# Row broadcasts of the mLSTM heads in four row groups of the array, and the normaliser product in four column groups

## The chip, the cores and the metric

The kernel runs on one core of one Trainium2 chip, in one launch. The metric is the device time of a run in microseconds, given as the median of several runs. The engines named below are TensorE (PE in the profile; its weight loads are listed as PEld), VectorE (DVE), ScalarE (ACT), GpSimd (POOL) and SyncE (SP).

## The reference

One inference step of a four-layer trunk. Layers 0 and 3 mix tokens with a bidirectional mLSTM, layer 1 with gated linear attention, layer 2 with neighbourhood attention. All arithmetic is f32. There are 128 context tokens and 256 latent tokens; the mLSTM has four heads of 512 channels and two directions. The context starts from a state of zero, the latent tokens from a given state `C0, n0, m0`. For one direction and one chunk the reference computes:

```python
m_t = jnp.maximum(inter, jnp.max(dmat, axis=-1))
s = jnp.einsum('bhtd,bhsd->bhts', qc, kc) * jnp.exp(dmat - m_t[..., None])
w_inter = jnp.exp(inter - m_t)
num = jnp.einsum('bhts,bhsv->bhtv', s, vc) + w_inter[..., None] * jnp.einsum('bhtd,bhdv->bhtv', qc, C)
den = jnp.sum(s, axis=-1) + w_inter * jnp.einsum('bhtd,bhd->bht', qc, n)
h = num / jnp.maximum(jnp.abs(den), jnp.exp(-m_t))[..., None]
```

The change touches how `m_t` and `exp(-m_t)` come to all partitions, the product of the queries with `n`, and the sum `den`.

## The kernel before

Activations lie with channels on the partitions and tokens along the free dimension (`W` = 385 columns: 128 context tokens, one empty column, 256 latent tokens; `TC` = 384 without the gap). Each engine has one instruction stream, written out in program order, and waits on semaphores for the others. All weights go through a ring of two buffers filled by SyncE's queue. Two PSUM banks, `acc`, take turns for nearly every product, numbered as tiles: TensorE waits until the tile two before has been moved out. Six more banks are one tensor, `mix`.

An mLSTM layer projects (`xm`, `z`), makes the gates, and then runs its four heads one after another. At the layer's start VectorE's `prepare` folds the gate weights: it waits for the fold's transposed tiles and then multiplies TensorE's fold products one by one (L1446). `gate_rows` builds, for both directions, rows of `m_t` on partitions 0 to 3 and 32 to 35 of `r_m`; ScalarE writes their exponents into `r_fl`, a tensor of the same 64 partitions (L1184).

In `head`, TensorE's order is:

1. Row broadcasts: a column of `ident`, repeated 128 times, picks one row of `r_m` or `r_fl` and spreads it over 128 partitions; four matmuls over 64 partitions and 384 columns, into four banks of `mix`. ScalarE turns them into `wi` (`w_inter`) and `fl`.
2. The scores of keys and queries, into the first two banks of `mix`. They wait until the head's keys, queries and values, the last of them `ktok`, have been moved out by ScalarE.
3. The queries times `n0`: for both directions a sum over four channel blocks with a column of `vec` repeated 128 times as weights, so that all 128 rows of the tile are equal. VectorE multiplies it with `wi` into `rd` (L1528), then makes `pm` from exponents and scores (L1533, L1534).
4. The new states of direction 0 (four products with `kw`, which GpSimd makes from `ktok`), moved out by ScalarE and stored by GpSimd's queue.
5. In the first layer's heads, one piece of the next layer's modulation: `mod_part`, eight matmuls in four column groups of 32, each group adding into its own 32 partitions, whose four partial sums `quad` adds up afterwards (`quad[p, c]` is 1 where `p % 32 == c`).
6. The denominators, per direction: `ones` times `pm`. VectorE adds `rd`, takes the maximum of the value, its negative and `fl`, the reciprocal, and scales the queries to `qs` (L1539 to L1552).
7. The states of direction 1, the normaliser's new state, in the first layer another `mod_part`, and then the product of `qs` with the initial state `C0`, 32 matmuls, and the values.

`ones`, `ones_d` and `ones_h` are stored matrices of 128 x 128 equal numbers, used for sums over partitions here, in the norms and in the GLA layer.

Of the kernel before, what the change touches and what calls it, by code (L numbers as in the profile page):

```python
# [26 lines left out]
P = 128  # L27
D = 1024
# [95 lines left out]
def trunk(nc, i, o):  # L124

    with ExitStack() as ctx:
# [15 lines left out]
        ones = sb("ones", P)  # L142
        ones_d = sb("ones_d", P)
        ones_h = sb("ones_h", P)
# [28 lines left out]
        with ExitStack() as st:  # L173
            xm = sb("xm", AT_ * (W + 2), stack=st)
            xc = sb("xc", AT_ * W, stack=st)
            z = sb("z", AT_ * W, stack=st)
            aq = sb("aq", HT * W, stack=st)
            ak = sb("ak", HT * W, stack=st)
            vtok = sb("vtok", NT * ADH, stack=st)
            ktok = sb("ktok", ADH, stack=st)  # L180
            kw = [sb(f"kw{d}", ADH, stack=st) for d in range(2)]
            bd = sb("bd", 3 * HT * P, stack=st)
            qs = [sb(f"qs{d}", HT * NLAT, stack=st) for d in range(2)]
            cst = [sb(f"cst{s}", 2 * ADH, stack=st) for s in range(2)]
            pm = [sb(f"pm{d}", 640, stack=st) for d in range(2)]
            fl = [sb(f"fl{d}", TC, stack=st) for d in range(2)]
            rd = [sb(f"rd{d}", TC, stack=st) for d in range(2)]
            wi = [sb(f"wi{d}", NLAT, stack=st) for d in range(2)]
            mask_f = sb("mask_f", TC, stack=st)
            mask_b = sb("mask_b", TC, stack=st)  # L190
            mask4 = sb("mask4", 32, stack=st)
            wt4 = sb("wt4", 3 * 4 * AT_, stack=st)
            cols = sb("cols", 4 * 64, stack=st)
            r_ab = sb("r_ab", 2 * TC, rows=64, stack=st)
            r_m = sb("r_m", TC, rows=64, stack=st)
            r_fl = sb("r_fl", TC, rows=64, stack=st)

        r_a, r_b = r_ab[:, 0:TC], r_ab[:, TC:2 * TC]
        nst = r_ab[0:2, 0:ADH]
# [101 lines left out]
        cols_ready = sem("cols_ready")  # L301
        bcast_ready = sem("bcast_ready")
# [206 lines left out]
        def _(pe):  # L509
# [118 lines left out]
            def norm(l):  # L628

                ps = [bank(tile("norm", l, n)) for n in range(2)]  # L630
                for k in range(KD):
                    pe.wait_ge(sq_ready, KD * l + k + 1)
                    for n, (c0, c1) in enumerate(HALVES):
                        ins = mm(ps[n][:, 0:c1 - c0], ones_d[:, :], h3[:, k, c0:c1], k == 0, k == KD - 1)
                        if k == KD - 1:
                            ins.then_inc(acc_ready, 1)
# [49 lines left out]
            def head(l, h):  # L686
# [6 lines left out]
                for n in range(4):  # L693
                    d = n % 2
                    src = r_m if n < 2 else r_fl
                    ins = mm(mix[:, seg((2 + n) * 512, TC)],
                             ident[0:64, 32 * d + h:32 * d + h + 1].to_broadcast([64, P]), src[:, :], True, True)
# [13 lines left out]
                for d in range(2):  # L711
                    ins = group(ps[:, d * NLAT:(d + 1) * NLAT],
                                [(vec[:, seg(V_N0 + ((ia * 2 + d) * AH + h) * HT + k, 1)].to_broadcast([P, P]),
                                  aq3[:, k, LAT:W]) for k in range(HT)])
# [13 lines left out]
                for d in range(2):  # L728
# [3 lines left out]
                    mm(ps[:, 0:P], ones[:, :], pm[d][:, 0:P], True, True)  # L732
                    mm(ps[:, P:TC], ones[:, :], pm[d][:, P:TC], True, False)
                    mm(ps[:, P:TC], ones[:, :], pm[d][:, TC:640], False, True).then_inc(den_ready, 1)
# [23 lines left out]
            def head_mean(l, h):  # L758
                H = AH * A_BEFORE[l] + h
                ps = bank(headtile(l, h, N_MEAN))  # L760
                for k in range(HT):
                    pe.wait_ge(hs_moved, HT * H + k + 1)
                    ins = mm(ps[:, 0:W], ones_h[:, :], h3[:, k, :], k == 0, k == HT - 1)
                ins.then_inc(acc_ready, 1)

            def head_square(l, h):
                H = AH * A_BEFORE[l] + h
                ps = bank(sqtile(l, h))
                for k in range(HT):
                    pe.wait_ge(lnsq_ready, HT * H + k + 1)  # L770
                    ins = mm(ps[:, 0:W], ones_h[:, :], h3[:, HT + k, :], k == 0, k == HT - 1)
# [122 lines left out]
            def gla_rms(l, h):  # L894
                pe.wait_ge(osq_ready, h + 1)
                group(bank(rmstile(l, h))[:, 0:TC], [(ones[:, :], gsq[:, 2 * h + e, :]) for e in range(2)]
# [446 lines left out]
        def _(dve):  # L1343
# [11 lines left out]
            for t, x in ((vrow[:, :], 0.0), (rowp[:, :], 0.0), (eps[:, :], EPS), (ones[:, :], 1.0),  # L1355
                         (ones_d[:, :], 1.0 / D), (ones_h[:, :], 1.0 / ADH), (sc[:, :], 0.0),
# [61 lines left out]
            def prepare(l):  # L1418
# [19 lines left out]

                w5 = wt4.rearrange("p (m o f) -> p m f o", m=3, o=4)
# [71 lines left out]
            def head(l, h):  # L1511
# [15 lines left out]
                for d in range(2):  # L1527
                    ins = tt(rd[d][:, P:TC], wi[d][:, :], acc[t % 2][:, d * NLAT:(d + 1) * NLAT], ALU.mult)  # L1528
# [7 lines left out]
                for d in range(2):  # L1536
                    den = mix[:, seg((2 + d) * 512, TC)]
                    dve.wait_ge(den_ready, 2 * H + d + 1)
                    stt(fl[d][:, 0:P], den[:, 0:P], -1.0, fl[d][:, 0:P], ALU.mult, ALU.max)  # L1539
                    ins = tt(rd[d][:, P:TC], den[:, P:TC], rd[d][:, P:TC], ALU.add)  # L1540
                link(ins)
                for d in range(2):
                    ins = stt(fl[d][:, P:TC], rd[d][:, P:TC], -1.0, fl[d][:, P:TC], ALU.mult, ALU.max)
                link(ins)
                for d in range(2):
                    tt(rd[d][:, 0:P], mix[:, seg((2 + d) * 512, P)], fl[d][:, 0:P], ALU.max)
                    ins = tt(rd[d][:, P:TC], rd[d][:, P:TC], fl[d][:, P:TC], ALU.max)
# [370 lines left out]
```

## Time and profile before

| | us |
|---|---|
| median of 3 runs | 1812.33 (1811.25 to 1813.67) |
| span of the profiled execution, first to last instruction | 1805.2 |
| PE busy | 1629.5 (90%) |
| PEld busy | 1005.0 (56%) |
| DVE busy | 608.9 (34%) |
| ACT busy | 495.5 (27%) |
| POOL busy | 167.2 (9%) |

The profile gives the span of its execution and no other time of it; the median of the runs lies 7.1 us above the span. A matmul of f32 operands appears as two PE instructions, each with its own weight load. Instructions of one line, name and shape that follow each other are merged in the timeline, with their count. "PEclk" is the granted clock of TensorE as a share of its full speed. What stands in brackets behind an instruction is the time for which its engine had been idle before it and what ended that.

### The profile page before, as it was taken

To read this page: it belongs to the slowest core of one execution; us is meant where nothing else is said; L and a number is where in the kernel's file an instruction comes from. 1 tells how busy PE (TensorE), PEld (TensorE's weight loads), DVE (VectorE), ACT (ScalarE), POOL (GpSimd) and SP (SyncE) were. 2 spreads that over 40 slices of the span, in tenths; PEclk is the share of its full clock that TensorE was granted. 3 is DMA by queue.
4 is the path that set the end of the run, shared out by engine and by line. 5 is a ranking of instruction groups with operands and counts; after the bars stand their busy time and mean duration, and the time that the engine had idled before them with its cause. 6 is when DMAs were issued, how large, how long until landed. Compare 5 with 4: busy or idle time off the path is not lost.

```text
span 1805.2 us, 16418 instructions
## 1 busy us (share of the span) xinstructions
PE 1629.5 (90%) x6325; PEld 1005.0 (56%) x6325; DVE 608.9 (34%) x1020; ACT 495.5 (27%) x944; POOL 167.2 (9%) x158
## 2 busy tenths in 40 slices
PE   4898999999989899967889998789899988999898
PEld 2454545766665554556555545555455556666655
DVE  1432004346340202365420344541532024645410
ACT  2201234334420114342211213441102243344200
POOL 1000001101100000043035000001000000111000
PEclk9999998999999999988999999899899989999999
DMA  5325222243322321254048233343032212112221
GB/s 190 140 93 186 93 93 93 93 150 131 117 71 93 121 93 47 93 193 157 0 126 178 93 105 105 129 153 99 19 125 95 93 47 93 47 71 70 92 76 54
DMA packets 96692, 185.97 MB, mean 103 GB/s; under 512 B 4881, under 2 KB 21681, under 8 KB 96625
## 3 DMA queue, kind: packets, MB, share of 16 engines
q1 hardware_dynamic: 87368, 158.40, 25.6%
q0 software_dynamic: 8640, 26.46, 4.9%
q8 instruction: 48, 0.79, 0.2%
q10 hardware_dynamic: 616, 0.16, 0.1%
q14 instruction: 20, 0.16, 0.0%
HBM read 164.47 MB, written 20.54 MB: 102 GB/s over the span
## 4 chain that ended last, share of the span: by engine, by line
PE 83%; DVE 8%; ACT 4%; DMA 2%; issue 2%; SPq 1%; DVEq 0%; ACTq 0%
PE acc L517 67%; PE mix L517 15%; DMA ring<-in_w_mod 2%; DVE dx L1637 1%; DVE hT L1568 1%; DVE rd L1550 1%; PE acc L582 1%; DVE fqk L1673 1%; PE mix L944 1%; DMA cst<-in_c_k_g 1%; DVE mix L1386 1%; ACT cp L1311 0%; DVE rstd L1684 0%; DVE gat L1652 0%; ACT cpt L1317 0%
## 5 line engine op out<-in xcount | busy, mean ns | idle before, releaser
L517 PE MATMUL acc<-hT,ring 128*128 128x385 f32 x1664 | 548.7, 491 | 15.8 <-DVE hT L1393 14.4
L517 PEld LDWEIGHTS acc<-hT,ring 128*128 128x128 f32 x1664 | 317.8, 192 | 244.4 <-issue 22.8
L517 PE MATMUL acc<-z,ring 128*128 128x385 f32 x512 | 166.8, 487 | 2.8 <-ACT rstd L1016 1.8
L517 PEld LDWEIGHTS acc<-z,ring 128*128 128x128 f32 x512 | 96.6, 189 | 73.0 <-issue 5.1
L517 PE MATMUL mix<-qs,ring 128*128 128x256 f32 x512 | 115.9, 388 | 10.8 <-DVE qs L1552 10.8
L517 PEld LDWEIGHTS mix<-qs,ring 128*128 128x128 f32 x512 | 99.1, 195 | 32.4 <-issue 18.6
L1405 DVE SCALAR_TENSOR_TENSOR y<-acc,modv,y 128x128 f32 x64 | 23.4, 413 | 216.4 <-PE acc L517 216.4
L517 PE MATMUL acc<-ring,hT 128*128 128x512 f32 x192 | 84.4, 601 | 0.0
L517 PE MATMUL acc<-xc,bd 128*128 128x385 f32 x128 | 53.6, 539 | 16.0 <-DVE hT L1568 8.4
L517 PE MATMUL acc<-vtok,kw 128*128 128x512 f32 x128 | 61.9, 611 | 1.8 <-ACT cst L1016 1.8
L517 PEld LDWEIGHTS acc<-ring,hT 128*128 128x128 f32 x192 | 37.0, 193 | 47.3 <-issue 47.3
L1490 DVE SCALAR_TENSOR_TENSOR pm<-pm,fl 64x384 f32<-64x384 f32 x2 | 1.1, 551 | 179.0 <-ACT fl L1181 179.0
L1016 ACT ACTIVATE cst<-acc 128x512 f32<-128x512 f32 x64 | 38.0, 597 | 83.0 <-PE acc L517 76.0
L1156 ACT COPY xm<-acc 128x385 f32 x32 | 15.4, 480 | 163.3 <-PE acc L517 163.3
L1078 ACT ACTIVATE hT<-y x24 | 12.6, 525 | 169.6 <-DVE y L1405 169.2
L517 PE MATMUL acc<-ring,sc 128*32 128x512 f32 x384 | 51.2, 654 | 7.3 <-DMA ring<-in_w_mod 7.3
L1812 POOL TENSOR_SCALAR kw<-ktok,cols 128x512 f32<-128x512 f32 x16 | 34.4, 2153 | 244.4 <-ACT ktok L1016 234.0
L517 PE MATMUL acc<-hT,ones_h 128*128 128x385 f32 x128 | 44.7, 491 | 9.1 <-ACT hT L1151 9.1
L1568 DVE TENSOR_TENSOR hT<-hT,acc 128x385 f32<-128x385 f32 x32 | 15.6, 551 | 108.3 <-PE acc L517 108.3
L517 PE MATMUL acc<-gr,ring 128*128 128x385 f32 x128 | 44.6, 510 | 6.8 <-ACT rstd L1016 6.4
L1470 DVE TENSOR_SCALAR xc<-xm,vec x32 | 15.4, 481 | 104.7 <-ACT xm L1156 104.7
L1706 DVE RECIPROCAL cqr<-cqr 128x385 f32<-128x385 f32 x8 | 20.5, 2558 | 81.6 <-ACT cqr L1016 81.6
(299 smaller groups left out, 2108.0 us busy)
## 6 DMA issues: line engine op xcount, KB each, us to landing
ring<-in_w_mod SPq DMA_DIRECT2D x48, 1024.0 KB, 7.4
ring<-in_a_w_in SPq DMA_DIRECT2D x32, 1024.0 KB, 7.4
ring<-in_state_mlstm_C SPq DMA_DIRECT2D x16, 1024.0 KB, 7.7
out_new_C<-cst POOLq DMA_DIRECT2D x32, 512.0 KB, 3.3
ring<-in_a_w_out SPq DMA_DIRECT2D x16, 1024.0 KB, 7.8
ring<-in_c_w_in SPq DMA_DIRECT2D x16, 1024.0 KB, 7.5
ring<-in_b_w_in SPq DMA_DIRECT2D x12, 1024.0 KB, 6.4
ring<-in_b_w_out SPq DMA_DIRECT2D x4, 1024.0 KB, 6.3
```

Of the source, the lines that this page charges most:

```text
L517: return nc.tensor.matmul(out, lhsT=lhsT, rhs=rhs, start=start, stop=stop)
L582: ins = nc.tensor.transpose(out(ps), src, ident[0:src.shape[0], 0:src.shape[0]])
L944: ins = nc.tensor.transpose(mix[:, seg(4 * 512 + b * P, P)], cp[h % 2][:, b * P:(b + 1) * P], ident[:, :])
L1016: nc.scalar.activation(out, src(ready(n)), func, **kw_).then_inc(acc_moved[n % 2], 1)
L1386: link(nc.vector.reciprocal(inv, rstd[:, :]))
L1405: ins = stt(yc, ps[:, seg(c, n)], modv[:, bass.ds(it * 4 + (2 * (2 * KD + e) + r), 1)], yc, ALU.mult, ALU.add)
L1550: link(nc.vector.reciprocal(rd[d][:, :], rd[d][:, :]))
L1568: tt(h3[:, e, :], h3[:, e, :], acc[t % 2][:, 0:W], ALU.subtract).then_inc(cen_ready if e < HT - 1 else acc_moved[t % 2], 1)
L1637: ins = tt(dx[level % 2][:, d * BH * TC:d * BH * TC + tc].rearrange("p (b t) -> p b t", t=size), src, src[:, :, mid:mid + 1].to_broadcast( ...
L1673: tt(f, f, gq, ALU.mult).then_inc(lq_ready, 1)
L1706: link(nc.vector.reciprocal(r3[:, k, :], r3[:, k, :]))
L1812: nc.gpsimd.tensor_scalar(kw[d][:, :], ktok[:, :], cols[:, seg(192 + 32 * d + h, 1)], None, ALU.mult).then_inc(kw_ready, 1)
```

## The change

Three things change in the mLSTM heads, and one besides. `r_m` and `r_fl` become the lower and upper half of one tensor of 128 partitions, so that the four wanted rows lie in four different groups of 32 partitions, and each row broadcast is a matmul over one such group. The product with `n0` puts the four channel blocks into four column groups of the array: the weights of a block are 32 columns in which the two directions alternate, prepared once a layer in `n0q` by VectorE. What comes out are partial sums, block by block on 32 partitions each, even rows for one direction, odd rows for the other. VectorE multiplies the tile with each direction's `wi`, and an added matmul with `quad` as weights sums the right rows into the denominators, all in PSUM. VectorE's later steps then run over 384 columns at once. Besides, the three matrices of ones become single columns read with a stride of zero.

```diff
-        ones = sb("ones", P)
-        ones_d = sb("ones_d", P)
-        ones_h = sb("ones_h", P)
+        ones_1 = sb("ones_1", 1)
+        ones_d1 = sb("ones_d1", 1)
+        ones_h1 = sb("ones_h1", 1)
+        ones, ones_d, ones_h = (t.to_broadcast([P, P]) for t in (ones_1, ones_d1, ones_h1))
...
+            n0q = sb("n0q", AH * HT * 32, stack=st)
             r_ab = sb("r_ab", 2 * TC, rows=64, stack=st)
-            r_m = sb("r_m", TC, rows=64, stack=st)
-            r_fl = sb("r_fl", TC, rows=64, stack=st)
+            r_mf = sb("r_mf", TC, stack=st)
...
+        r_m, r_fl = r_mf[0:64, :], r_mf[64:P, :]
...
                 for n in range(4):
-                    d = n % 2
-                    src = r_m if n < 2 else r_fl
+                    r = slice(32 * n, 32 * n + 32)
                     ins = mm(mix[:, seg((2 + n) * 512, TC)],
-                             ident[0:64, 32 * d + h:32 * d + h + 1].to_broadcast([64, P]), src[:, :], True, True)
+                             ident[r, 32 * n + h:32 * n + h + 1].to_broadcast([32, P]), r_mf[r, :], True, True)
...
                 ps = bank(headtile(l, h, N_QN))
-                for d in range(2):
-                    ins = group(ps[:, d * NLAT:(d + 1) * NLAT],
-                                [(vec[:, seg(V_N0 + ((ia * 2 + d) * AH + h) * HT + k, 1)].to_broadcast([P, P]),
-                                  aq3[:, k, LAT:W]) for k in range(HT)])
+                pe.wait_ge(n0_ready, ia + 1)
+                for k in range(HT):
+                    ins = mm(ps[32 * k:32 * k + 32, 0:NLAT], n0q[:, seg(32 * (HT * h + k), 32)], aq3[:, k, LAT:W],
+                             True, True)
...
-                    mm(ps[:, 0:P], ones[:, :], pm[d][:, 0:P], True, True)
-                    mm(ps[:, P:TC], ones[:, :], pm[d][:, P:TC], True, False)
-                    mm(ps[:, P:TC], ones[:, :], pm[d][:, TC:640], False, True).then_inc(den_ready, 1)
+                    mm(ps[:, 0:P], ones, pm[d][:, 0:P], True, True)
+                    if d == 0:
+                        moved(pe, headtile(l, h, N_QN))
+                    mm(ps[:, P:TC], ones, pm[d][:, P:TC], True, False)
+                    mm(ps[:, P:TC], ones, pm[d][:, TC:640], False, False)
+                    mm(ps[:, P:TC], quad[:, d:d + 1].to_broadcast([P, P]), rd[d][:, P:TC], False, True
+                       ).then_inc(den_ready, 1)
...
+                n0 = vec[:, seg(V_N0 + 32 * A_BEFORE[l], 32)].rearrange("p (d n) -> p n d", d=2)
+                nc.vector.tensor_copy(n0q.rearrange("p (n x d) -> p n x d", x=16, d=2),
+                                      n0.unsqueeze(2).to_broadcast([P, AH * HT, 16, 2])).then_inc(n0_ready, 1)
...
                 for d in range(2):
-                    ins = tt(rd[d][:, P:TC], wi[d][:, :], acc[t % 2][:, d * NLAT:(d + 1) * NLAT], ALU.mult)
+                    ins = tt(rd[d][:, P:TC], wi[d][:, :], acc[t % 2][:, 0:NLAT], ALU.mult)
...
                 for d in range(2):
-                    den = mix[:, seg((2 + d) * 512, TC)]
                     dve.wait_ge(den_ready, 2 * H + d + 1)
-                    stt(fl[d][:, 0:P], den[:, 0:P], -1.0, fl[d][:, 0:P], ALU.mult, ALU.max)
-                    ins = tt(rd[d][:, P:TC], den[:, P:TC], rd[d][:, P:TC], ALU.add)
+                    ins = stt(fl[d][:, :], mix[:, seg((2 + d) * 512, TC)], -1.0, fl[d][:, :], ALU.mult, ALU.max)
                 link(ins)
                 for d in range(2):
-                    ins = stt(fl[d][:, P:TC], rd[d][:, P:TC], -1.0, fl[d][:, P:TC], ALU.mult, ALU.max)
-                link(ins)
-                for d in range(2):
-                    tt(rd[d][:, 0:P], mix[:, seg((2 + d) * 512, P)], fl[d][:, 0:P], ALU.max)
-                    ins = tt(rd[d][:, P:TC], rd[d][:, P:TC], fl[d][:, P:TC], ALU.max)
+                    ins = tt(rd[d][:, :], mix[:, seg((2 + d) * 512, TC)], fl[d][:, :], ALU.max)
                 link(ins)
```

The remaining lines of the diff replace `ones_d[:, :]` and the like by the new names and initialise the single columns.

## Rows read from the trace of the kernel before

**Rows 1.** The page's chain that ended last: shares by engine.

```profile
PE 83%; DVE 8%; ACT 4%; DMA 2%; issue 2%; SPq 1%; DVEq 0%; ACTq 0%
```

**Rows 2.** Timeline of one head: start, length, engine, line, operation [idle before].

```profile
1541.13 1.55 PE L517 MATMUL mix<-r_m,ident 64*128 64x384 f32 x4
...
1541.24 0.60 ACT L1016 ACTIVATE ktok<-acc 128x512 f32<-128x512 f32 x1 [0.30 <-PE acc L517]
...
1541.94 4.69 POOL L1812 TENSOR_SCALAR kw<-ktok,cols 128x512 f32<-128x512 f32 x2 [39.54 <-ACT ktok L1016]
...
1543.90 4.21 PEld L517 LDWEIGHTS mix<-aq,ak 128*128 128x128 f32 x24 [0.55 <-issue]
...
1544.01 0.47 ACT L1111 ACTIVATE wi<-mix,m_all 128x256 f32<-128x256 f32 x1 [0.88 <-PE mix L517]
...
1548.14 3.43 PEld L517 LDWEIGHTS acc<-aq,vec 128*128 128x128 f32 x16
...
1551.60 0.41 PEld L517 LDWEIGHTS acc<-vtok,kw 128*128 128x128 f32 x2
...
1552.01 0.75 DVE L1528 TENSOR_TENSOR rd<-wi,acc 128x256 f32<-128x256 f32 x2 [4.85 <-PE acc L517]
```

**Rows 3.** The same timeline, from the denominators to the initial state's product.

```profile
1553.48 0.55 DVE L1533 TENSOR_TENSOR pm<-pm,mix 128x384 f32<-128x384 f32 x1
...
1555.70 2.34 PE L517 MATMUL mix<-pm,ones 128*128 128x128 f32 x12
...
1558.08 0.29 DVE L1539 SCALAR_TENSOR_TENSOR fl<-mix,fl 128x128 f32<-128x128 f32 x1 [0.46 <-PE mix L517]
...
1558.73 0.76 DVE L1543 SCALAR_TENSOR_TENSOR fl<-rd,fl 128x256 f32<-128x256 f32 x2
...
1560.72 2.55 DVE L1550 RECIPROCAL rd<-rd 128x384 f32<-128x384 f32 x1
...
1565.13 15.74 PE L517 MATMUL mix<-qs,ring 128*128 128x256 f32 x64 [2.01 <-DVE qs L1552]
```

**Rows 4.** Groups by shape: count, then busy us, mean ns of one.

```profile
L517 PE MATMUL acc<-aq,vec 128*128 128x256 f32 x128 | 28.9, 378 | 0.0
...
L517 PEld LDWEIGHTS acc<-hT,ones_h 128*128 128x128 f32 x128 | 23.1, 190 | 26.7 <-issue 13.8
...
L517 PEld LDWEIGHTS acc<-aq,vec 128*128 128x128 f32 x128 | 24.2, 189 | 3.5
```

**Rows 5.** Timeline in the attention layer: products of two 64-row groups.

```profile
1121.86 0.60 PE L517 MATMUL mix<-ck,cq 64*128 64x256 f32 x4
```

**Rows 6.** Timeline of a modulation product in column groups, and the next job.

```profile
364.43 0.16 PEld L517 LDWEIGHTS acc<-ring,sc 128*32 128x32 f32 x8
...
364.43 1.92 PE L517 MATMUL acc<-ring,sc 128*32 128x512 f32 x16
...
366.29 2.04 PEld L517 LDWEIGHTS mix<-pm,ones 128*128 128x128 f32 x12 [0.84 <-issue]
```

**Rows 7.** That first-layer head: modulation columns, then the second modulation product.

```profile
373.20 1.05 PE L517 MATMUL acc<-quad,mst 128*128 128x2 f32 x8
...
374.95 1.92 PE L517 MATMUL acc<-ring,sc 128*32 128x512 f32 x16 [0.70 <-DMA ring<-in_w_mod]
```

**Rows 8.** Timeline: VectorE's first fold product, first and last mLSTM layer.

```profile
39.42 0.42 DVE L1446 TENSOR_TENSOR kw<-acc,wt 128x256 f32<-128x256 f32 x1 [34.39 <-PE acc L517]
...
1273.98 0.42 DVE L1446 TENSOR_TENSOR kw<-acc,wt 128x256 f32<-128x256 f32 x1 [0.81 <-PE acc L517]
```

**Rows 9.** Windows over the initial state's product: busy us by engine, PEclk.

```profile
1565.20:1580.40 15.20, 15.20 (x63) 13.10 (x64) 9.14 (x11) 0.63 (x2) 0.00 (x0) 0.89 0.06 21
...
1626.80:1640.00 13.20, 13.20 (x62) 11.62 (x63) 9.13 (x11) 1.57 (x4) 0.38 (x1) 1.00 0.11 40
```

**Rows 10.** The chain in order of time: start, length, what ended last.

```profile
1565.13 20.08 PE mix L517 x88
...
1626.73 18.40 PE mix L517 x88
```

More of the change, by code:

```diff
@@ L301, in trunk @@
         cols_ready = sem("cols_ready")
+        n0_ready = sem("n0_ready")
         bcast_ready = sem("bcast_ready")
@@ L633, in norm @@
                     for n, (c0, c1) in enumerate(HALVES):
-                        ins = mm(ps[n][:, 0:c1 - c0], ones_d[:, :], h3[:, k, c0:c1], k == 0, k == KD - 1)
+                        ins = mm(ps[n][:, 0:c1 - c0], ones_d, h3[:, k, c0:c1], k == 0, k == KD - 1)
                         if k == KD - 1:
@@ L762, in head_mean @@
                     pe.wait_ge(hs_moved, HT * H + k + 1)
-                    ins = mm(ps[:, 0:W], ones_h[:, :], h3[:, k, :], k == 0, k == HT - 1)
+                    ins = mm(ps[:, 0:W], ones_h, h3[:, k, :], k == 0, k == HT - 1)
                 ins.then_inc(acc_ready, 1)
@@ L770, in head_square @@
                     pe.wait_ge(lnsq_ready, HT * H + k + 1)
-                    ins = mm(ps[:, 0:W], ones_h[:, :], h3[:, HT + k, :], k == 0, k == HT - 1)
+                    ins = mm(ps[:, 0:W], ones_h, h3[:, HT + k, :], k == 0, k == HT - 1)
                 ins.then_inc(acc_ready, 1)
@@ L895, in gla_rms @@
                 pe.wait_ge(osq_ready, h + 1)
-                group(bank(rmstile(l, h))[:, 0:TC], [(ones[:, :], gsq[:, 2 * h + e, :]) for e in range(2)]
+                group(bank(rmstile(l, h))[:, 0:TC], [(ones, gsq[:, 2 * h + e, :]) for e in range(2)]
                       ).then_inc(acc_ready, 1)
@@ L1353, in _ @@
             stt = nc.vector.scalar_tensor_tensor
-            for t, x in ((vrow[:, :], 0.0), (rowp[:, :], 0.0), (eps[:, :], EPS), (ones[:, :], 1.0),
-                         (ones_d[:, :], 1.0 / D), (ones_h[:, :], 1.0 / ADH), (sc[:, :], 0.0),
+            for t, x in ((vrow[:, :], 0.0), (rowp[:, :], 0.0), (eps[:, :], EPS), (ones_1, 1.0),
+                         (ones_d1, 1.0 / D), (ones_h1, 1.0 / ADH), (sc[:, :], 0.0),
                          (y3[:, :, NCTX:LAT], 0.0)):
```

## The prediction, made before the change was run

> **What bounds the kernel now.** I read the page's chain of work first, then the timeline of single heads, then the instruction groups by shape, then the granted clock by stretch. The chain that ended last lies on TensorE for 83% of the span [rows 1], so what is taken out of TensorE's stream counts wherever nothing else is late in its place. That has to be looked up in the heads, since the change touches little else.
>
> There are eight mLSTM heads (four in the first layer, four in the last). The clean example is the second head of the last layer [rows 2]. TensorE starts the row broadcasts at 1541.13 and the first weight load of the scores at 1543.90: 2.77 us. The product of the queries with the normaliser state takes from the load at 1548.14 to the next job's load at 1551.60: 3.46 us. Throughout, TensorE is the late one: VectorE waits 4.85 us for that product, ScalarE 0.88 us for the broadcasts. (The program counts an f32 matmul as two instructions.) The stretch 1541 to 1552 is thus PE's own time.
>
> The other half of a head begins with the denominators [rows 3]: TensorE starts them at 1555.70, VectorE turns them into a reciprocal from 1560.72, and TensorE stands idle for 2.01 us until `qs` arrives at 1565.13. There VectorE's chain sets the end.
>
> **The change part by part.**
>
> *Row broadcasts in four row groups.* Price of a column first: 16 instructions of 256 columns in 3.46 us [rows 2] are 0.216 us each, 0.845 ns a column. Eight instructions of 384 columns would be 2.60 us; 2.77 are seen, so about 0.17 us goes for entering and leaving the other shape of the array. If the four groups run side by side, two rounds of 0.324 us remain, plus 0.17: 0.82 us, a saving of 1.95. Four row groups at once are not in the trace. Two are: in the attention layer the 64-row products come in pairs, and four instructions of 256 columns fill 0.60 us there [rows 5]. One such instruction lasts 0.38 us by itself [rows 4], so the last began 0.22 after the first: one round later, not three, and the pair overlaps in full. The bounds are therefore nothing gained (groups one after another: about 2.8 us), pairs (four rounds: 1.5 us, saving 1.3) and all four (0.8). I take all four, since four column groups do overlap [rows 6] and each group here has its own bank of `mix`.
>
> *Queries times normaliser state in four column groups.* Eight matmuls become four, 16 instructions become 8. The nearest row is the modulation product, which has this very shape with 512 columns [rows 6]: 16 instructions take from 364.43 to the next job's load at 366.29, 1.86 us, where four rounds of 512 columns are 1.73. So: full overlap, and 0.13 us for leaving. Two rounds of 256 columns are 0.43 us; with 0.13 for leaving and, an estimate, half of that for entering, 0.63 us instead of 3.46. Saving 2.83, bounded below by 2.1 if the second round's four weight loads lie open at the 0.19 us of a full one [rows 4].
>
> In that product eight weight loads fall into the first 0.16 us [rows 6], so the second round's weights are loaded while the first round's matmuls stream. The Trainium skill ("TensorE: Matmul & The Clock Gate", Part 3, what overlaps and what doesn't) says that a weight load overlaps running matmuls only when its row group differs; column groups all use every row. By that rule the lower bound would hold, and eight heads would give back up to 6 us, 1781; the row shows otherwise, and I go by the row.
>
> *Weights by a stride of zero* (`ones`, `ones_d`, `ones_h`, and the `quad` column). The old `vec` operand already is such a weight: its loads take 189 ns, those of the stored `ones_h` 190 [rows 4]. Nothing, either way.
>
> *Denominators.* One more matmul of 256 columns per direction, two instructions, 0.43 us; the second direction's sum is finished 0.86 us later. Before, VectorE sees it at 1558.08, 2.38 us after the start, and reaches the reciprocal 2.64 us later [rows 3], eight operations on. After: seen at 3.24 us; one `scalar_tensor_tensor` of 384 columns (0.57 us, from 0.38 for 256), then two maxima of 384 (0.55 each by the row of that width), 1.7 us. Together 4.9 us against 5.02, links apart: I count 0. Behind the denominators the second set of state products starts 0.86 us later; before `qs` TensorE had 2.01 us to spare. In the first layer's heads with two modulation products the cover is thinner: the modulation columns at 373.20 and then 0.70 us of waiting for the ring's transfer [rows 7]. 0.86 against 0.70 loses about 0.15 us in two heads, 0.3 in all; that transfer is itself started by the first modulation product, which comes earlier by the full gain, so the wait moves along and does not grow.
>
> *The new wait* in the denominators (the product must have left its bank) has only its own two matmuls and the second direction behind it; VectorE writes `pm`, which the same place already awaits, after it has read that bank. Free.
>
> *Copy into `n0q`*, twice, about 0.7 us by its 512 columns (0.55 for 384, [rows 3]). It stands ahead of the fold's first product, where VectorE had waited 34.39 and 0.81 us [rows 8]. Hidden, the second time barely; without the cover 1.4 us in all. The smaller `memset`s lie in the same 34 us. `r_fl` written to the upper partitions is the same ScalarE instruction, twice in the program; I count nothing.
>
> *What is late next in the first half.* ScalarE can take the broadcasts at most 0.88 us earlier than now, because it is free only from 1543.13 (1544.01 less 0.88, [rows 2]). Its share and VectorE's exponents so move by 0.88 us and the product by 4.8, which leaves VectorE 4.85 + 0.88 - 4.8 = 0.9 us of waiting: still TensorE. The first head of each layer I count as the others. The scores need `ktok`, done at 1541.84; they would start at 1541.13 + 0.82 = 1541.95. On the edge, perhaps 0.1 us in six heads. `kw` is done at 1546.63; the states would begin at 1546.8. Enough, narrowly.
>
> Sum: 1.95 + 2.83 = 4.78 us a head, eight heads 38.2; less 0.3 (modulation) and 0.4 (`ktok`): 37.5 us. The profiled span is 1805.2 us; the median of the runs, 1812.33, lies 7.1 above it. 1805.2 - 37.5 = 1767.7, and with 7.1: **1774.8 us**.
>
> **The rivals.**
>
> *Row groups overlap only in part.* Pairs: 0.65 us a head less gain, 5.2 in all: 1780. None: 1.95 x 8 = 15.6: 1790. Against it: the pairs and the four column groups. 0.13, most of it pairs.
>
> *The clock.* Stretches of lower granted clock fall into some heads. After the wait for `qs`, the products up to the end of the head's sums (88 instructions) took 20.08 us in the second head of the last layer and 18.40 in the third [rows 10]; the granted clock was 0.89 and 1.00 [rows 9]. A stretch at 1.2 GHz, the lower of the two levels, so costs about 1.7 us. The change takes dense columns out of a part that then waits for VectorE and ScalarE, so more heads may fall: five more are 8.5 us, 1783. Some may as well be spared: up to 4 us less, 1771. The Trainium skill ("TensorE: Matmul & The Clock Gate", HAM oscillation) says that a stream of matmuls broken by waits gets its clock halved again and again. Here only some heads show it. 0.12 for a time near 1783.
>
> *The gain is caught by ScalarE and VectorE.* The 0.9 us left and the two narrow places (`ktok`, `kw`) turn into waits of 0.5 to 1 us in each head: 4 to 8 us less, up to 1783. 0.10.
>
> *Slower.* One mechanism: the clock falls in every head and does not return while the initial state's product runs. That product at 1.2 GHz throughout costs 13 us more a head. It decides from 4.7 us a head on, 2.8 slow stretches of 1.7 us. Against it: a mean of 0.89 over that product says that where the clock fell, it was soon back. 0.02, at about 1820 or more. That the change does nothing (both products unaltered in time, 0.2% being about what a measurement here tells from no change, 3.6 us) contradicts [rows 6]: 0.02, 1812.
>
> **How the numbers follow.** As worked out: 0.61, 1770 to 1779. Pairs or none 0.13, clock 0.12, caught 0.10, nothing 0.02, slower 0.02. The likeliest time is 1774.8. Downward the range takes the spared slow stretches and the bounds of the switching times, 1768; upward the pairs, the clock and the caught gain, 1786; outside stay the unoverlapped groups and the last two cases. Faster by over 0.2%: 0.61 + 0.13 + 0.12 + 0.10 = 0.96; within 0.02; slower 0.02.
>
> **What would show it.** Right: the broadcasts as eight instructions within about 0.8 us, the product as eight in 0.6, denominators of 16 instructions about 0.86 us longer, the same 5 us from their start to the reciprocal, and every head shorter by 4 to 5 us with the layers between unchanged. Wrong: broadcasts over 1.3 us (no four groups); the scores' first load waiting for ScalarE's `ktok`; VectorE's `rd` no longer waiting for TensorE; a clock under 1 in the initial state's product of most heads; or a fold that waits for the copy.

## The result, and the profile after

| kernel | median us | range | ratio to the kernel before |
|---|---|---|---|
| before | 1812.69 | 1811.25 to 1813.67 (4 executions) | |
| after | 1764.36 | 1760.44 to 1765.3 (4 executions) | 0.9728 [0.9707, 0.9749] |

The change saves 48.3 us. The forecast was faster, 1774.8 us with a range of 1768 to 1786; the time lies 3.6 us below that range. The profiled execution of the new kernel has a span of 1763.2 us, 42.0 less than the one of before, and a time of 1764.88.

Two lines of the new kernel's page, the chain by engine (the answer to [rows 1]) and the group of the product with the incoming state (in its last column the idle time before it):

```profile
PE 84%; DVE 8%; ACT 4%; issue 2%; DMA 2%; SPq 1%; DVEq 0%; ACTq 0%
...
L520 PE MATMUL mix<-qs,ring 128*128 128x256 f32 x512 | 112.8, 381 | 7.8 <-DVE qs L1555 7.8
```

The chain still lies on TensorE. The timeline of the new kernel, third head of the last layer (start, length, engine, line, operation, idle time before it), which answers to [rows 2, 3]:

```profile
1570.45 0.93 PE L520 MATMUL mix<-r_mf,ident 32*128 32x384 f32 x8
...
1571.38 4.21 PEld L520 LDWEIGHTS mix<-aq,ak 128*128 128x128 f32 x24 [0.61 <-ACT ktok L1022]
...
1575.92 0.16 PEld L520 LDWEIGHTS acc<-aq,n0q 128*32 128x32 f32 x8 [0.33 <-issue]
1575.92 0.64 PE L520 MATMUL acc<-aq,n0q 128*32 128x256 f32 x8
1576.49 0.30 PEld L520 LDWEIGHTS acc<-vtok,kw 128*128 128x128 f32 x2 [0.41 <-issue]
...
1576.63 0.75 DVE L1537 TENSOR_TENSOR rd<-wi,acc 128x256 f32<-128x256 f32 x2 [1.01 <-PE acc L520]
...
1580.21 1.25 PE L520 MATMUL mix<-pm,ones 128*128 128x128 f32 x6
...
1581.30 0.59 PE L520 MATMUL mix<-rd,quad 128*128 128x256 f32 x2
...
1583.45 0.56 DVE L1547 SCALAR_TENSOR_TENSOR fl<-mix,fl 128x384 f32<-128x384 f32 x1 [0.96 <-PE mix L520]
...
1585.10 2.55 DVE L1553 RECIPROCAL rd<-rd 128x384 f32<-128x384 f32 x1
...
1589.52 14.05 PE L520 MATMUL mix<-qs,ring 128*128 128x256 f32 x64 [1.57 <-DVE qs L1555]
```

From the first broadcast to the scores' first load it is now 0.93 us (2.77 in [rows 2]); from the product's first load to the states' 0.57 (3.46); VectorE waits 1.01 us for that product (4.85). The whole third head of the last layer takes 55.07 us from one head's broadcasts to the next's, where the same head took 59.90: 4.83 us less. The second and third head of layer 0, which carry two modulation products, gain 4.54 each, the fourth 4.77. With 4.54 taken for the first and 4.83 for all four of the last layer, eight heads give 4 x 4.83 + 4.77 + 3 x 4.54 = 37.7 us: what the changed instructions are worth where the granted clock is whole in both kernels. The first head of either layer and the second of the last gain more in these two profiles (7.20, 8.23 and 6.36 us). The rest of the 48.3, 10.6 us, is in none of the gains counted so.

The chain of the new kernel in order of time (start, length, count), the four products with the incoming state in the last layer together with the values, and below it a window over the third (busy us of PE, PEld, DVE, ACT, POOL, granted clock, DMA share, GB/s); they answer to [rows 10, 9]:

```profile
1479.10 18.39 PE mix L520 x88
...
1534.44 18.40 PE mix L520 x88
...
1589.52 18.39 PE mix L520 x88
...
1644.59 18.39 PE mix L520 x88
```

```profile
1589.50:1603.00 13.50, 13.48 (x63) 11.90 (x64) 9.22 (x11) 1.16 (x3) 0.00 (x0) 1.00 0.11 40
```

No 20.08 is left, and the granted clock in this window is 1.00 (0.89 over the long product in [rows 9]). That is where to look first for the 10.6 us.

### The profile page after: what moved, and what is told of

The parts are those of the page before. It is cut to its first block, busy times and chain, and to the rows that moved or that the text cites. A ratio compares the mean times of both kernels' runs of the same rounds, so it can differ in the third digit from the quotient of the medians.

```text
span 1763.2 us, 16314 instructions
## 1 busy us (share of the span) xinstructions
PE 1593.7 (90%) x6293; PEld 974.8 (55%) x6293; DVE 601.1 (34%) x974; ACT 496.4 (28%) x944; POOL 167.2 (9%) x158
## 4 chain that ended last, share of the span: by engine, by line
PE 84%; DVE 8%; ACT 4%; issue 2%; DMA 2%; SPq 1%; DVEq 0%; ACTq 0%
PE acc L520 68%; PE mix L520 14%; DMA ring<-in_w_mod 1%; DVE dx L1640 1%; PE acc L585 1%; DVE hT L1571 1%; DVE rd L1553 1%; DVE fqk L1676 1%; PE mix L950 1%; DMA cst<-in_c_k_g 1%; DVE mix L1392 1%; ACT cp L1317 0%; DVE rstd L1687 0%; DVE gat L1655 0%; ACT cpt L1323 0%
## 5 line engine op out<-in xcount | busy, mean ns | idle before, releaser
L520 PEld LDWEIGHTS acc<-ring,hT 128*128 128x128 f32 x192 | 37.0, 194 | 47.4 <-issue 47.4
```

The costliest lines, as they stand in the source:

```text
L520: return nc.tensor.matmul(out, lhsT=lhsT, rhs=rhs, start=start, stop=stop)
```

## The experiments

Times are medians. The kernel before stood at 1811.3 us beside the first four, at 1810.53 beside the two with a filled wait and at 1810.63 beside the other four; beside the new kernel itself it stood at 1812.69. Differences to the new kernel, which was not run again beside these, are therefore sure to about 2 us only. One execution of each is profiled.

**The kernel before, again.** No edit.

> The kernel before, unchanged, so that spans and clocks of its ordinary executions are seen. Theory (the execution profiled first was a fast one, and what lies around a span is some 1.7 us, as in the changed kernel): time 1811 to 1814, span 1.5 to 2 us below each time, mean clock below 0.960, near 0.957. Rival (the old kernel carries 7 us around its span): spans near 1805 at a clock of 0.960 beside times near 1812.

Measured: 1812.84 us (1804.49 to 1816.96, 10 executions), ratio 1.0013 [0.9996, 1.0029]. Its profiled execution has a span of 1810.6 us and took 1813.06. The chain of that execution, the fourth head of layer 0 and the last layer, and a window over the third head's product there:

```profile
502.27 20.08 PE mix L517 x88
...
1505.51 20.08 PE mix L517 x88
...
1567.20 20.08 PE mix L517 x88
...
1628.79 20.08 PE mix L517 x88
...
1690.38 20.08 PE mix L517 x88
```

```profile
1628.80:1644.00 15.20, 15.20 (x63) 13.05 (x64) 9.19 (x11) 0.36 (x1) 0.00 (x0) 0.89 0.04 13
```

All four heads of the last layer have the long product here, and the fourth of layer 0; the profile behind the prediction had two in all [rows 10 show one of each]. In the 24 executions of the kernel before in this measurement the time lies 1.7 to 2.8 us above the span, and the spans run from 1802.8 to 1815.2. So 1805.2 lies near the low end of what this kernel takes. The span of the repeat is 5.4 us longer, and three more long products are 5.1 of these. (TensorE also waits 1.9 us longer for the ring's transfer in two heads of layer 0, and other places are together some 1.6 us shorter.) Most of the 7.1 us between that span and the median are thus stretches at the lower clock which that execution happened to miss.

**The row groups alone**, in the kernel before:

```diff
+            r_mf = sb("r_mf", TC, stack=st)
...
-                             ident[0:64, 32 * d + h:32 * d + h + 1].to_broadcast([64, P]), src[:, :], True, True)
+                             ident[r, 32 * n + h:32 * n + h + 1].to_broadcast([32, P]), r_mf[r, :], True, True)
```

> The kernel before with the row broadcasts alone in four row groups. Theory (each edit is worth what its own instructions save): scores start 0.9 us after the broadcasts instead of 2.77, 1.85 us a head, 15 us in all, some 1797. Rival (part of the 48 us belongs to nothing that the heads' instructions show): 20 us or more.

Measured: 1786.22, ratio 0.9859 [0.9842, 0.9875]. Timeline, the first head's long product and the third head's broadcasts in the last layer, and the chain's piece for the fourth head of layer 0:

```profile
1490.63 15.74 PE L517 MATMUL mix<-qs,ring 128*128 128x256 f32 x64 [2.56 <-DVE qs L1551]
...
1586.47 0.93 PE L517 MATMUL mix<-r_mf,ident 32*128 32x384 f32 x8
1587.42 4.59 PE L517 MATMUL mix<-aq,ak 128*128 128x128 f32 x24
```

```profile
491.45 21.45 PE mix L517 x88
```

A head without a long product takes 58.05 us, 1.85 less than before: 14.8 for eight, as worked out. 25.1 were saved, so the rival has the time. The other 10 us are stretches at the lower clock only in part. Of the last layer's four products the first took 20.08, the others 18.39 or 18.40, but the fourth head of layer 0 has one of 21.45. Set against the profile of the repeat, which is 25.5 us longer, that makes 3.7 us; about 3 are waits for the ring's transfer in the second and third head of layer 0 (2.01 and 1.33 us there, none here), and 3.8 lie in the first heads of the two layers, where the scores ran at a granted clock of 0.62 and 0.77 and run at 1.00 here.

**The column groups alone**: the new kernel with the old row broadcasts and, to find room for them, `modr` in unused columns of `vec`.

```diff
-        modr = sb("modr", 3 * KD * 2)
+        modr = vec[:, 3 * P + 64:3 * P + 64 + 3 * KD * 2]
...
-                             ident[r, 32 * n + h:32 * n + h + 1].to_broadcast([32, P]), r_mf[r, :], True, True)
+                             ident[0:64, 32 * d + h:32 * d + h + 1].to_broadcast([64, P]), src[:, :], True, True)
```

> The changed kernel with the row broadcasts as before (64 partitions, one after another); the product in column groups, the added matmul and the shorter VectorE chain stay. Theory: 2.9 us a head from the product and about 0.3 behind it, 24 us, some 1788; together with the row groups alone about 40 us, the rest of the 48 being the clock in some heads. Rival: near 1770, the row groups being hidden behind the wait for ktok.

Measured: 1781.51, ratio 0.9832 [0.9814, 0.985]. It keeps the added matmul, VectorE's joined steps and the narrow ones of the new kernel. The third head takes 56.92 us, 2.98 less: 23.8 for eight, and 29.8 were saved, 6.5 more than expected. All four products of the last layer took 18.40. Row groups and column groups alone save 54.9 us between them, more than the 48.3 of both: by their own instructions it is 14.8 + 23.8 = 38.6 against 37.7. That fits stretches and waits which can be spared only once.

**The denominators alone**: `rd` added by a matmul (with `ident` as weights) and VectorE's joined steps, in the kernel before.

```diff
-                    mm(ps[:, P:TC], ones[:, :], pm[d][:, TC:640], False, True).then_inc(den_ready, 1)
+                    mm(ps[:, P:TC], ones[:, :], pm[d][:, TC:640], False, False)
+                    mm(ps[:, P:TC], ident[:, :], rd[d][:, P:TC], False, True).then_inc(den_ready, 1)
...
```

> The kernel before with the denominators alone changed: rd added by a matmul (ident as weights, since all rows are equal here) and VectorE's steps over 384 columns. Theory: denominators 0.86 us longer, VectorE's chain 1 us shorter, the reciprocal at most 0.2 us earlier, nothing in the first three heads: 1810 to 1813. Rival (the shorter chain is where the unexplained part comes from): 1803 to 1807.

Measured: 1804.33 (1803.49 to 1809.05), ratio 0.9961 [0.9947, 0.9975]. The product with the incoming state begins 0.13 us earlier in the third head, about 1 us for eight heads, and 7 were saved: the time of the rival, though the shorter chain of VectorE isn't what gives it. Timeline, the second head of the last layer:

```profile
1566.60 1.02 PE L517 MATMUL acc<-ktok,cols 128*2 128x512 f32 x2
1569.19 3.04 PE L517 MATMUL mix<-qs,ring 128*128 128x256 f32 x13 [1.56 <-DVE qs L1549]
```

TensorE's own work now reaches further into the time in which VectorE makes `qs`: it stands idle for 1.56 us in all four heads of the last layer, where the ordinary execution of before shows 2.56, 2.56, 2.34 and 2.55. All four products took 18.39 or 18.40. (The profiled execution is the slowest of the five, 1809.05 us; what it loses against the others lies in other places, such as the last layer's first head, 5.36 us from the broadcasts to the scores where the repeat shows 3.06. So the 7 us are told by the median and the waits by this profile.)

**The narrow ones alone**, for the 2.7 us that the new kernel's first head began later (282.92 against 280.26):

```diff
-        ones_d = sb("ones_d", P)
+        ones_d1 = sb("ones_d1", 1)
```

(and the same for `ones` and `ones_h`)

> The kernel before, with its three 128-column tiles of equal numbers (the column-sum weights) read from single columns repeated, and nothing else of the change. Theory: such weights load as fast as the stored ones, and what the new kernel lost in the start-up (its first row broadcasts begin 2.7 us later) is clock and not these weights: no change, within 3 us of the kernel before in the same call (1808 to 1815). Rival: reading one column again and again makes each such load slower, and every column sum of the eight heads and of the norms pays: over 8 us slower.

Measured: 1810.6, ratio 1.0 [0.9979, 1.0022]. A cost of the weights beyond 4 us is ruled out. In the profiles of this study that head's broadcasts begin anywhere from 278.8 to 282.9; 2.7 us there are the scatter of executions.

**Row groups in pairs**, in the new kernel, 64 rows to a product:

```diff
-                for n in range(4):
-                    r = slice(32 * n, 32 * n + 32)
+                for n in (0, 2, 1, 3):
+                    r = slice(0, 64) if n < 2 else slice(64, P)
```

> The new kernel with its four row broadcasts taken two by two: each product uses 64 rows of the array (rows 0 to 63 for the first two, 64 to 127 for the others) in the order first half, second half, first half, second half, so that no more than two can run at once. Theory: products run at once as far as their rows differ, so the 8 instructions take about half of the 2.77 us that they took one after the other, 1.5 us against 0.93 with four groups; scores 0.5 to 0.6 us later in each of eight heads, 4 to 5 us in all, 1768 to 1770. Rival (the four are short because each uses few rows, not because they run at once): with 64 rows each, as before, 2.77 us again, 1.85 a head, 15 us, 1779.

Measured: 1766.38, ratio to before 0.9738 [0.9704, 0.9772], 2 us above the new kernel. Timeline:

```profile
1573.48 1.56 PE L520 MATMUL mix<-r_mf,ident 64*128 64x384 f32 x8
1574.97 4.62 PE L520 MATMUL mix<-aq,ak 128*128 128x128 f32 x24
```

1.49 us from the broadcasts to the scores, 0.56 more than with four groups, and the head 0.56 longer (55.63): so groups run at once as far as their rows differ, and the gain doesn't come of few rows alone. 4.5 us were due in all and 2 are seen; ranges of 1762.7 to 1769.03 and 1760.44 to 1765.3 are too wide to say more.

**A longer wait**: the new kernel with one more reciprocal ahead of the scaled queries.

```diff
+                link(nc.vector.reciprocal(fl[0][:, :], rd[0][:, :]))
```

> The new kernel with one more reciprocal of VectorE (2.55 us, its result unused) ahead of the two that the scaled queries wait for, so that in each of the eight heads TensorE stands idle about 2.5 us longer ahead of the product with the incoming state. Theory of the clock: where TensorE has stood so long, the product that follows begins at the lower clock, as it did in the kernel before (20.08 against 18.39 us), so the price is more than the waits: eight waits of 2.1 to 2.55 us (17 to 20) and 5 to 8 stretches of 1.7 us (8 to 14), in all 25 to 34 us, 1789 to 1798. Rival (the stretches come by chance or from the old forms of the products and not from a wait): 17 to 20 us, 1781 to 1785, with all products at 18.3 to 18.5 us.

Measured: 1788.32, ratio to before 0.9861 [0.9826, 0.9895], 24.0 above the new kernel. The product starts 14 us later in all, summed over the eight heads (2.6 in five of them, 1.35 in two; in the first it starts 1.6 earlier). The chain, last layer, and the third head's wait in the timeline:

```profile
1487.22 20.67 PE mix L520 x88
...
1547.42 21.29 PE mix L520 x88
...
1607.96 20.04 PE mix L520 x88
...
1667.27 21.10 PE mix L520 x88
```

```profile
1607.96 15.70 PE L520 MATMUL mix<-qs,ring 128*128 128x256 f32 x64 [4.15 <-DVE qs L1556]
```

All four products are long, by 1.65 to 2.9 us, 9.5 together, as the theory of the clock had it, and the fourth of layer 0 is by 1.4, behind a wait of 4.15 too. Its sum, 25 to 34, was a little too high: the first three heads of layer 0 have other work in that place, so their delay was small and their products stayed short.

**The longer wait, filled**: the same kernel, with unused products ahead of the wait (`ia` is 1 in the last layer, `h` is the head).

```diff
+                for _ in range(3 if ia or h == AH - 1 else 1):
+                    mm(mix[:, 0:512], ktok[:, 0:P], ktok[:, 0:512], True, True)
```

> The kernel of the longer wait (the new kernel with one more reciprocal, 1788.3 us) with unused products of 512 columns ahead of the wait for the scaled queries: three in five heads, one in the first three heads of layer 0, some 2.6 us of a wait of 3 to 4 us. Theory of the clock: the longer wait itself costs what the product is delayed, 14 us over the eight heads, whether the engine stands idle or works in it; the stretches at the lower clock, which four heads of layer 3 show behind the idle wait (1.7 to 2.9 us a head, some 9 us in all), go: 1776 to 1781. Rival (those stretches do not come from standing idle): 1786 to 1790, as without the products.

Measured: 1774.65, ratio to before 0.9805 [0.9776, 0.9834], 13.7 us under the same kernel without them. The chain again, the first and the fourth head of the last layer:

```profile
1480.72 18.42 PE mix L520 x88
...
1653.77 18.43 PE mix L520 x88
```

The products are short again, the two in between too (18.43). They start as late behind their head's broadcasts as in the kernel above, within 0.1 us, but for the first head of the last layer, where it is 1.7 us earlier. So TensorE's standing still, now 0.69 to 1.29 us in the five heads, is what differs.

**The wait filled in the kernel before**: the same two added lines, with `range(2 if ia or h == AH - 1 else 0)`: two products in the five heads that wait.

> The kernel before with work added: in the five heads where TensorE waits for the scaled queries (10.8 to 12.6 us in all in the two profiles of that kernel) two products of 512 columns, their result unused, stand ahead of that wait. They take about 1.9 us of a wait of 2.1 to 2.6 us, so by their length alone they cost nothing and give nothing. Theory of the clock: it is the standing idle there that makes the product with the incoming state begin at the lower clock; filled, the four heads of layer 3 keep 59.9 us where the two profiles show 61.6 to 61.7 in one to three of them, and the kernel becomes 3 to 7 us faster: 1804 to 1808. Rival (the stretches have another cause): within 2 us of the kernel before, or slower by what the products overrun the wait.

Measured: 1803.15 (1800.45 to 1808.84, 12 executions), ratio 0.9962 [0.9946, 0.9978]: 7.4 us faster with work added. Timeline of the third head of the last layer, and a window over its product:

```profile
1622.31 1.02 PE L517 MATMUL acc<-ktok,cols 128*2 128x512 f32 x2
1623.27 1.98 PE L517 MATMUL mix<-ktok 128*128 128x512 f32 x4
1625.09 13.98 PE L517 MATMUL mix<-qs,ring 128*128 128x256 f32 x64
```

```profile
1625.00:1639.00 14.00, 14.00 (x66) 12.28 (x66) 9.12 (x11) 1.04 (x3) 0.00 (x0) 1.00 0.09 33
```

The second and third head of the last layer take 59.94 and 59.99 us where the ordinary execution shows 61.69 and 61.59.

**The denominators direction by direction**, in the new kernel; VectorE finishes the first direction's queries before it reads the second's denominators, and a count keeps TensorE from writing over these.

```diff
...
+                        if d == 0 and e == 1:
+                            pe.wait_ge(den_read, 2 * H + 2)
...
-                    ins = stt(fl[d][:, :], mix[:, seg((2 + d) * 512, TC)], -1.0, fl[d][:, :], ALU.mult, ALU.max)
-                link(ins)
-                for d in range(2):
-                    ins = tt(rd[d][:, :], mix[:, seg((2 + d) * 512, TC)], fl[d][:, :], ALU.max)
-                link(ins)
-                for d in range(2):
+                    link(stt(fl[d][:, :], mix[:, seg((2 + d) * 512, TC)], -1.0, fl[d][:, :], ALU.mult, ALU.max))
+                    tt(rd[d][:, :], mix[:, seg((2 + d) * 512, TC)], fl[d][:, :], ALU.max).then_inc(den_read, 1)
+                    dve.wait_ge(den_read, 2 * H + d + 1)
```

> The new kernel, with VectorE's eight steps between the denominators and the scaled queries done for the first direction to the end before the second direction begins, so that the first scaled queries need 4 steps instead of 6 ahead of them. A new count keeps TensorE from writing over the second direction's denominators before VectorE has read them: the products of the first block need no wait, those of the second do. Theory: the wait for the scaled queries that stands ahead of the product with the incoming state (7.8 us over eight heads) goes, and no other takes its place, since the second direction's queries are needed only after 16 products: 1756 to 1759. Rival: the second direction's reading of the denominators comes after the first's long chain, so the new count is the wait that remains and the time stays within 2 us (1763 to 1766); it can also be that a wait shortened by 1 us is worth more, since a stretch of half clock that follows it in the first heads goes too: down to 1753.

Measured: **1752.98** (1751.6 to 1755.01), ratio to before 0.9674 [0.9641, 0.9707], the fastest of the study, 11.4 us under the new kernel. Timeline of the third head of the last layer:

```profile
1576.55 1.22 DVE L1555 TENSOR_TENSOR qs<-aq,wi 128x1024 f32<-128x1024 f32 x1
...
1577.69 0.55 DVE L1550 SCALAR_TENSOR_TENSOR fl<-mix,fl 128x384 f32<-128x384 f32 x1
...
1578.27 14.08 PE L521 MATMUL mix<-qs,ring 128*128 128x256 f32 x64
```

The wait for `qs` is gone, the head is 1.60 us shorter (53.47), and no other wait stands in its place. Five heads gain 1.2 to 1.6 us so, 7.6 together, and the first head of layer 0 another 2.85 (58.65 against 61.50); its third loses 1.0. Of the 2.85, 1.2 are its wait for the ring's transfer (0.30 us against 1.50) and 1.4 its second modulation product, 1.92 us at a granted clock of 1.00 where the new kernel shows 3.30 at 0.55; the loss is such a wait again (0.89). So the last rival, that a stretch in the first heads goes too, has the time and shows in one head. In the two profiles the heads also begin 3.3 us earlier, which is the scatter named above. Why the forecast of 1756 to 1759 was 3 us too high is not settled beyond that.

## Why the prediction was right, and where it was wrong

**Right, step by step.** Four row groups overlap: 0.93 us against the 0.82 worked out. The scores' first load waits for `ktok`, which the prediction also named as a sign of being wrong; it costs the 0.1 us that its sum had. The product saves 2.89 us behind its first load against 2.83; 0.30 us more than before lie ahead of it (0.33 of issue; 0.07 had been counted for entering), and 0.28 come back before the denominators (3.72 us from the states' first load to them, 4.00 in the third head of before). The second direction's denominators reach VectorE 3.24 us after their start, the number of the prediction. VectorE waits 1.01 us for the product, against 0.9. From the denominators to the product with the incoming state 0.13 us are won where 0 was counted. Sum: 4.83 us a head against 4.78, and 37.7 for eight against 37.5 after the deductions.

The layer-0 step was a little small: 0.29 us a head for the modulation, in two heads, against 0.15. Timeline of the new kernel's second head of layer 0, which answers to [rows 7]; the wait for the ring's transfer is gone, and TensorE runs through:

```profile
365.86 1.92 PE L520 MATMUL acc<-ring,sc 128*32 128x512 f32 x16
367.71 4.58 PE L520 MATMUL mix<-qs,ring 128*128 128x256 f32 x20
```

The copy into `n0q` is hidden, as said: VectorE's fold in the new kernel, answering to [rows 8], still waits for TensorE right behind it:

```profile
38.67 0.43 DVE L1446 COPY n0q<-vec 128x512 f32<-128x512 f32 x1 [34.12 <-ACT wt L1022]
39.78 0.42 DVE L1455 TENSOR_TENSOR kw<-acc,wt 128x256 f32<-128x256 f32 x1 [0.69 <-PE acc L520]
...
1255.88 0.42 DVE L1455 TENSOR_TENSOR kw<-acc,wt 128x256 f32<-128x256 f32 x1 [0.24 <-PE acc L520]
```

**Wrong: the last line of the sum**, "1805.2 - 37.5 = 1767.7, and with 7.1". The 7.1 us were carried over whole from the median of one set of executions to the span of another, as if they lay around the span. Only about 2 of them do (1.7 in the new kernel). The other 5 were stretches at 1.2 GHz that ordinary executions have and the profiled one had missed, and the change takes those away with their cause. Of the 10.4 us by which the forecast was too high, 5.4 are this term (7.1 against 1.7), 4.5 the span (1767.7 worked out, 1763.2 measured; the two long products that the profile before did have are 3.4 of it), and 0.5 the distance of the new kernel's profiled execution from its median.

**Wrong: the clock, in sign.** The prediction expected that heads made shorter would fall into the low clock, at 8.5 us more, and gave "up to 4 us less" for the opposite. It had the price right, 1.7 us a stretch. What it lacked was the condition. One half stood in [rows 10, 3]: the head with the long product had stood idle for 2.01 us ahead of it. The other half is in the same profile, in the third head of the last layer, whose product is short behind 1.07 us (the first line is ScalarE's, waiting for GpSimd's store of the states):

```profile
1622.08 1.08 ACT L1016 ACTIVATE cst<-acc 128x512 f32<-128x512 f32 x2 [3.99 <-DMA out_new_C<-cst]
...
1622.73 1.99 PE L517 MATMUL acc<-vtok,kw 128*128 128x512 f32 x4 [1.38 <-ACT cst L1016]
...
1626.73 14.05 PE L517 MATMUL mix<-qs,ring 128*128 128x256 f32 x64 [1.07 <-DVE qs L1552]
```

That head stands idle about as long, but in two parts, with 3 us of products between them.

Five heads wait for `qs` in the kernel before, the fourth of layer 0 and the four of the last layer; in the twelve profiled executions that makes 60. In 21 of them TensorE stood idle for 2.01 us or more right ahead of the product, and 16 of these products were long (19.79 us and more): 11 of 16 behind 2.01 to 2.56 us, all 5 behind 3.79 to 4.15. In the other 39 it waited 1.57 us or less, or not at all, and no product was long (18.35 to 18.43; in the kernel of before with the filled wait after taking off the added products, which lie in the same piece of the chain in two heads). The five that stayed short behind 2.55 or 2.56 us show that the wait is not the whole condition.

Why the wait fell is a step that the prediction costed at nothing: the matmul added to the denominators. It pushes TensorE's own work 0.86 us further into the wait, which was seen as harmless cover and is a gain. With VectorE's joined steps, and without the rest, it saves 7 us, of which about 1 by its instructions; filling the wait with useless work saves 7.4. Of the 10.6 us left over, some 7 are so shown to come from that wait. In the row-groups kernel the wait stayed at 2.55 to 2.56 us in three of the five heads, and two of their products were long; in the two heads with 1.05 and 1.14 us the idle time is split by a wait of 1.3 to 1.4 us for `cst`, as in the lines above.

The profile of the repeat, a more ordinary execution, shows what the rest is made of. The new kernel's is 47.4 us shorter: 37.7 by the counted gains, 8.4 by five long products, 2.7 more in the first head of layer 0, and 1.9 more in its second and third, whose waits for the ring's transfer are longer in the repeat than in [rows 7]:

```profile
374.96 1.92 PE L517 MATMUL acc<-ring,sc 128*32 128x512 f32 x16 [2.01 <-DMA ring<-in_w_mod]
```

Against that, its heads begin 4.0 us later, and 0.7 us are left. This is one pair of executions; how far the ring's waits and the later start belong to the change was not tested.

In the first head of layer 0 TensorE's scores ran at a mixed clock. One window of each kernel over them, before and after (the second takes in the product behind the scores):

```profile
283.60:290.50 6.90, 6.90 (x24) 6.02 (x24) 2.18 (x6) 3.06 (x6) 0.47 (x1) 0.60 0.00 0
```

```profile
283.00:288.30 5.30, 5.30 (x32) 4.07 (x32) 2.18 (x6) 3.45 (x7) 3.12 (x2) 1.00 0.00 0
```

The granted clock was 0.60 and is 1.00, and the scores take 4.5 us instead of 7.1. Timeline of the same scores with the row groups alone and with the column groups alone:

```profile
281.49 4.62 PE L517 MATMUL mix<-aq,ak 128*128 128x128 f32 x24
```

```profile
284.69 7.27 PE L520 MATMUL mix<-aq,ak 128*128 128x128 f32 x24
```

So it goes with the row groups: in all six profiles with the old broadcasts the scores take 7.1 to 7.2 us there, at 0.61 to 0.62, and in all six with the broadcasts in groups or pairs 4.5 to 4.6, at 1.00. Why the clock holds then is open. In the last layer's first head the scores ran at about 0.75 before and after, and what it gains beside the long product is in the broadcasts, 4.66 us at 0.58 before and 1.16 at 0.72 after.

The other rivals fell: four groups overlap, not two, and ScalarE and VectorE caught no gain but the 0.1 us at `ktok`.

## What to carry to other kernels

A profile is one execution: set its span against the spans of others of the same kernel, and ask which stretches differ, before the distance to the median is carried over. A wait of TensorE ahead of a long product costs more than its length once the clock falls behind it, so work moved into such a wait, or even added to it, can shorten a kernel. Products that use a part of the array's rows or columns can share it: count them by rounds, not by instructions.

## What the runs showed of the hardware that was not expected

Work without a use made a kernel faster: two products of 512 columns in five heads, 1803.15 against 1810.53 us, and three where the wait had been lengthened, 1774.65 against 1788.32. The granted clock in the product behind the filled wait is 1.00 where it was 0.89. The Trainium skill ("TensorE: Matmul & The Clock Gate", HAM oscillation) has streams of matmuls broken by waits start anew at the lower clock. These runs agree in most heads: 11 of 16 products behind an idle time of 2.01 to 2.56 us ran partly at it.

Column groups of one product load their second round of weights while the first round streams: eight loads in 0.16 us, eight instructions in 0.57 us to the next job's load. The prediction's row of another product had shown it, and the new product repeats it, against the rule of the Trainium skill ("TensorE: Matmul & The Clock Gate", Part 3, what overlaps and what doesn't) that a weight load overlaps running matmuls only when its row group differs.
